# A hybrid encoder layer on eight cores: tile 3's work moved ahead of the lookups, the first owner's own dot ahead of its partner dot

## The chip, the cores and the metric

The kernel runs on the 8 cores of one Trainium2 chip, as one program per core with no traffic between the cores. The metric is the device time in microseconds (us) of the slowest core. Cores 0 to 3 are one die, cores 4 to 7 the other.

## What is computed

One layer of a streaming encoder for 256 tokens of 2048 features and 16 meta tokens: a projection, attention beside a short convolution, an output projection, and then the part that this case is about, a retrieval layer over 16384 single-neuron experts. For each token and each of 8 heads the 16 best experts are picked by their keys; each expert has a row `u` and a row `v` of 2048 numbers:

```python
idx = i1 * N_KEYS + i2                       # 16 experts a head and token
g = softmax(best_s)
a = gelu(einsum('thkd,td->thk', expert_u[idx], x))
return einsum('thk,thkd->td', g * a, expert_v[idx])
```

A residual and a layer norm end the layer.

## The kernel before

Each core owns 32 tokens and computes their output. Most of its time goes on reading weights and expert rows from HBM. A ring of 15 buffers in SBUF takes first the weights, in the order of a list on SyncE's queue, then the expert rows.

The 128 partitions stand for 32 tokens times 4 groups of heads. With 2 heads in a group and 16 experts a head there are 32 *tiles*: tile g holds, for each of the 128 pairs of token and group, one expert's rows `u` and `v` (16 KB together, 2 MB a tile). GpSimd gathers them with one indirect DMA a tile (line 417), into 7 pairs of ring buffers. A gather waits in GpSimd's order of issue: for its row numbers, and until TensorE's mix of the tile seven earlier has freed the pair (`used["v"]`).

Per tile, VectorE forms the dot of `u` with the token's row (`weigh`, line 1356), ScalarE applies the gelu and makes from it a 128 x 32 matrix of weights (`mix`), and TensorE multiplies it with `v` into the output rows in PSUM (`mix_rows`, lines 837 and 839). The last two tiles come in pieces.

Some experts are wanted twice in a core. A *lookup* on TensorE and VectorE (lines 769 and 1404) finds, for the tiles from 4 on, whether another pair of partition and tile wants the same expert. If so, the later one is skipped: its row number is set out of range, so that nothing is moved for it (tiles from 9 on). The earlier one, in an *owner* tile (4 to 26), works for its *partner* token too. An owner tile therefore needs a second dot, with the partner token's row (`weigh_for_partner`, line 1369), which TensorE must first lay out: `turn_token_rows` (line 797) turns one-hot rows, ScalarE copies them (`copy_token_rows`, line 1048), and `spread_partner_h1` (line 809) multiplies them with the tokens' rows into four PSUM banks. `turn_gates` (line 817) and `pick_gate` (line 1378) fetch the partner's gate, and `join_rows` (line 1386) adds the partner's weight to the mixing matrix.

Each engine runs its list in the order in which the code is written. Around the change the order is by hand. VectorE: dots of tiles 1 and 2, all lookup reads with the row numbers of tiles 9 on behind the first 23, the partners' tokens, the first token rows (line 1444), the dot of tile 3, then the first owner, tile 4: its partner dot into a spare buffer, so that `u` is kept, the other token rows, its own dot (line 1458), its gate, row numbers of the last two tiles (`late_rows`, lines 1461 to 1466), the joining. From tile 5 on: own dot, joining of the tile before, partner dot, gate. TensorE: lookups, mix of tile 2, turn of the first token rows, spread for tile 4, mix of tile 3, turn of its gates, turn of the next token rows, then per owner the spread for the next one, the turn of its gates, the mix. ScalarE: copy of the first token rows, `mix(3)`, copy of the next. Before the mix of tile 30, TensorE runs 12 filler instructions (line 866).

Of the kernel before, what the change touches and what calls it, by code (L numbers as in the profile page):

```python
# [22 lines left out]
ALU = mybir.AluOpType  # L23
# [133 lines left out]
def build(nc, x_all, early_in, rows_in, middle_in, weights, peer_uv, out):  # L157
    ctx = ExitStack()

    def sb(name, shape, dt=F32):  # L160
        return ctx.enter_context(nc.sbuf_tensor(name, shape, dt))

    def sem(name):
        return ctx.enter_context(nc.semaphore(name))

    with ctx:
# [36 lines left out]
        dot, acted = sb("dot", [P, TILES, 2]), sb("acted", [P, TILES, 2])  # L203
# [29 lines left out]
        h1_rows = rows_sb[:, 0:D]  # L233
# [32 lines left out]
        used = {kind: sem(f"{kind}_used") for kind in ("ch", "kvq", "uq", "b", "uk", "uv", "wo", "pq", "u", "v")}  # L266
# [33 lines left out]
        counted, count_ready, h1_copied = sem("counted"), sem("count_ready"), sem("h1_copied")  # L300
        keys_ready, keys_made = sem("keys_ready"), sem("keys_made")
        token_gates_parted, token_gates_turned = sem("token_gates_parted"), sem("token_gates_turned")
        gate_inverted, weighted, partner_read = sem("gate_inverted"), sem("weighted"), sem("partner_read")
        token_gates_copied, gates_turned = sem("token_gates_copied"), sem("gates_turned")
        partner_gated, partner_weighted = sem("partner_gated"), sem("partner_weighted")
        tabled, key1T_copied = sem("tabled"), sem("key1T_copied")
# [6 lines left out]
        def pair(g):  # L313
            lo = 2 * (g % PAIRS)
            return ring[:, lo:lo + 2, :].rearrange("p s n -> p (s n)")

        def slot(kind, k, width=D):
            if kind in ("u", "v"):
                return pair(k)[:, 0:D] if kind == "u" else pair(k)[:, D:2 * D]
            return ring[:, PLACE[kind, k] % RING, 0:width]  # L320

        spare_slot = ring[:, RING - 1, :]
# [23 lines left out]
        def wait_gathered(eng, g):  # L346
            eng.wait_ge(gathered[g % PAIRS], 16 * (g // PAIRS + 1))
# [91 lines left out]
        def _(pe):  # L439
# [360 lines left out]

            def spread_partner_h1(i):

                if i == 1:
                    pe.wait_ge(partner_read, 1)
                elif i:
                    pe.wait_ge(used["u"], OWNERS[i - 1] + 1)
                pe.wait_ge(token_rowsT_copied, 1 + next(n for n, turn in enumerate(TURNS) if i < turn[1]))
                for j in range(J):
                    last = mm(ps[4 + j][:, :], token_rowsT(i)[rows_of(j), :], h1_rows[rows_of(j), j * 512:(j + 1) * 512],  # L809
                              start=True, stop=True)  # L810
                last.then_inc(partner_h1_ready, 1)
# [8 lines left out]
            def mix_rows(g):  # L820

                if g in OWNERS:
                    i = OWNERS.index(g)
                    if i + 1 < N_OWNERS:
                        spread_partner_h1(i + 1)
                        turn_gates(i + 1)
                    if i % 4 == 1 and i // 4 + 2 < len(TURNS):
                        turn_token_rows(i // 4 + 2)
                    pe.wait_ge(mixing_joined, i + 1)
                else:  # L830
                    pe.wait_ge(mixing_ready, g + 1)
                if g in LATE:
                    pe.wait_ge(next_to_last_v_landed, 16)
                else:
                    wait_gathered(pe, g)
                for j in range(J):
                    mm(out_most[rows_of(j), :], mixing[:, g, :], v_part(g, j, 0, 3), start=False, stop=False)  # L837
                for j in range(J):
                    last = mm(out_rest[rows_of(j), :], mixing[:, g, :], v_part(g, j, 3, 1), start=False, stop=False)  # L839
                last.then_inc(used["v"], 1)  # L840
# [11 lines left out]
            for i in range(N_ENTRIES):  # L852
                look_up(i)
            mix_rows(2)

            pe.wait_ge(lookup_read, N_ENTRIES)
            turn_token_rows(0)
            spread_partner_h1(0)
            mix_rows(3)
            pe.wait_ge(token_gates_copied, 1)  # L860
            turn_gates(0)
            turn_token_rows(1)
# [7 lines left out]
            g = TILES - 1  # L870
# [16 lines left out]
        def _(act):  # L887
# [66 lines left out]
            for i in range(HPG):  # L954
                act.wait_ge(shifted, i + 1)
                nc.scalar.activation(prob[:, i, :], prob[:, i, :], ACT.Exp, bias=smx[:, i, 1:2], scale=SCALE,
                                     accum_out=smx[:, i, 2:3]).then_inc(exped, 1)
# [43 lines left out]
            def mix(g):  # L1001

                act.wait_ge(used["u"], g + 1)
                n = 2 if g in OWNERS else 1
                nc.scalar.activation(acted[:, g, 0:n], dot[:, g, 0:n], ACT.Gelu).then_inc(gelu_done, 1)  # L1005
                act.wait_ge(gelu_done, g + 1)
                if g in OWNERS:
                    act.wait_ge(partner_gated, g - OWNERS[0] + 1)
                    nc.scalar.activation(partner_weight[:, g:g + 1], acted[:, g, 1:2], ACT.Copy,
                                         scale=partner_gate[:, g:g + 1]).then_inc(partner_weighted, 1)  # L1010
                nc.scalar.activation(weight[:, g:g + 1], acted[:, g, 0:1], ACT.Copy, scale=gate[:, g:g + 1]
                                     ).then_inc(weighted, 1)
                act.wait_ge(weighted, g + 1)
                nc.scalar.activation(mixing[:, g, :], same_token[:, 0:T], ACT.Copy, scale=weight[:, g:g + 1]
                                     ).then_inc(mixing_ready, 1)
# [28 lines left out]
            def copy_token_rows(turn):  # L1044
                lo, hi = TURNS[turn]
                act.wait_ge(token_rows_turned, turn + 1)
                at = slice(lo % 4 * P, (lo % 4 + hi - lo) * P)
                nc.scalar.copy(wide_places[lo // 4][:, at], ps[2][:, at]).then_inc(token_rowsT_copied, 1)

            copy_token_rows(0)  # L1050
            mix(3)
            copy_token_rows(1)
            for g in range(OWNERS[0], TILES):
                mix(g)
                i = g - OWNERS[0]
# [7 lines left out]
        def _(dve):  # L1063
# [167 lines left out]
            for i in range(HPG):  # L1231
# [27 lines left out]
                                           scalar=rms[:, 4:5], in1=attn_g, op0=ALU.mult, op1=ALU.mult  # L1259
# [89 lines left out]
            def weigh(g):  # L1349

                if g in LATE:
                    dve.wait_ge(late_u_landed[g - LATE[0]], 16)
                else:
                    wait_gathered(dve, g)
                owner = g in OWNERS
                ins = nc.vector.scalar_tensor_tensor(  # L1356
                    out=spare_slot if owner else slot("u", g), in0=slot("u", g),
                    scalar=1.0 if g < KEPT else keep[:, g:g + 1], in1=h1_rows, op0=ALU.mult, op1=ALU.mult,
                    accum_out=dot[:, g, 0:1])
                if not owner:  # L1360
                    ins.then_inc(used["u"], 1)
                else:
                    step(ins)

            def weigh_for_partner(g, o, done):

                dve.wait_ge(partner_h1_ready, OWNERS.index(g) + 1)
                settle()
                nc.vector.scalar_tensor_tensor(  # L1369
                    out=o, in0=slot("u", g), scalar=1.0, in1=partner_h1, op0=ALU.mult, op1=ALU.mult,  # L1370
                    accum_out=dot[:, g, 1:2]).then_inc(done, 1)

            def pick_gate(g):
                i = OWNERS.index(g)
                dve.wait_ge(gates_turned, i + 1)
                if i >= 2:
                    dve.wait_ge(partner_gated, i - 1)
                nc.vector.scalar_tensor_tensor(
                    out=picked[:, i % 2, :], in0=iota, scalar=column[:, g:g + 1], in1=ps[3][:, 0:P],
                    op0=ALU.is_equal, op1=ALU.mult, accum_out=partner_gate[:, g:g + 1]).then_inc(partner_gated, 1)  # L1380
# [14 lines left out]
            invert_gate_sum(1)  # L1395
            weigh(1)
            weigh(2)

            def read_lookup(i):
                g = LOOKED_UP[i]  # L1400
# [11 lines left out]
            for i in range(TILES - KEPT):  # L1412
# [5 lines left out]
                     op0=ALU.is_ge, op1=ALU.mult))  # L1418
            link(stt(out=row_f[:, skippable], in0=skipped[:, skippable], scalar=float(N_KEYS * N_KEYS),
                     in1=row_f[:, skippable], op0=ALU.mult, op1=ALU.add))  # L1420
# [3 lines left out]
            for i in range(TILES - KEPT, N_ENTRIES):  # L1424
# [8 lines left out]
                     op0=ALU.is_lt, op1=ALU.mult))  # L1433
# [6 lines left out]
                     op0=ALU.add, op1=ALU.mult))  # L1440

            def make_token_rows(lo, hi):
# [3 lines left out]
                   ).then_inc(token_rows_ready, 1)  # L1446

            make_token_rows(0, 4)
            weigh(3)


            g = OWNERS[0]
            wait_gathered(dve, g)
            weigh_for_partner(g, spare_slot, partner_read)
            make_token_rows(4, N_OWNERS)
            step(ts(keep[:, skippable], skipped[:, skippable], -1.0, 1.0, ALU.mult, ALU.add))
            dve.wait_ge(partner_read, 1)
            nc.vector.scalar_tensor_tensor(out=slot("u", g), in0=slot("u", g), scalar=1.0, in1=h1_rows, op0=ALU.mult,
                                           op1=ALU.mult, accum_out=dot[:, g, 0:1]).then_inc(used["u"], 1)
            pick_gate(g)  # L1460
            step(ts(late_rows[:, 0:2], row_f[:, LATE[0]:TILES], 2.0, None, ALU.mult))
            step(ts(late_rows[:, 2:3], row_f[:, LATE[0]:LATE[1]], 2.0, 1.0, ALU.mult, ALU.add))
            step(ts(late_rows[:, 3:4], row_f[:, LATE[1]:TILES], 4.0, 2.0, ALU.mult, ALU.add))
# [88 lines left out]
```

## Time and profile before

| | us |
|---|---|
| median of 3 runs | 430.3 (427.9 to 432.01) |
| profiled execution | 428.41 |
| its span on the slowest core (core 5) | 426.5 |
| spans of the eight cores | 418.8 to 426.5 |

| engine, core 5 | busy us | share of the span |
|---|---|---|
| PE (TensorE matmul) | 334.8 | 78% |
| DVE (VectorE) | 222.8 | 52% |
| ACT (ScalarE) | 78.6 | 18% |
| POOL (GpSimd) | 56.3 | 13% |

The DMA queues moved 137.94 MB in the span, at a mean of 323 GB/s. PE, DVE, ACT, POOL are the engines in the rows below; L1356 is line 1356 of the kernel. A row's bracket tells how long the engine had been idle and what ended that. A busy share is a mean over stages with different limits: it does not say which wait ends last in one of them.

### The profile page before, as it was taken

The page shows a single profiled execution, that of the slowest core. Times are in us where ns is not written, and L with a number is a line of the kernel's source. Part 1 is how long each engine was busy: PE and PEld are TensorE (multiplying, and loading weights), DVE is VectorE, ACT ScalarE, POOL GpSimd, SP SyncE. Part 2 cuts the span into 40 slices and gives each one's busy share as a digit, 9 for nine tenths or more (in the row PEclk, how much of TensorE's full clock was granted, in tenths as well). Part 3 has the DMA queues.
Part 4 walks back from the last instruction along what each step waited for, and adds up shares of the span by engine and source line. Part 5 has one row for each costly group of instructions (what it writes and reads, how often), then busy time and mean ns, then how long its engine had stood idle before and what let it go on. Part 6 is the DMA issues. An engine that isn't in the chain of part 4 may idle for free.

```text
span 426.5 us, 5690 instructions; the slowest of 8 cores (418.8 to 426.5 us)
## 1 busy us (share of the span) xinstructions
PE 334.8 (78%) x2276; PEld 166.2 (39%) x2276; DVE 222.8 (52%) x508; ACT 78.6 (18%) x217; POOL 56.3 (13%) x44
## 2 busy tenths in 40 slices
PE   2999999999978899978787766877586786757545
PEld 1444444444434475214334654723242333323123
DVE  4434000000361310121094695989999999999572
ACT  2532000000412120000030325022121223121122
POOL 1000000000000000000005100010342334435300
PEclk9999999999988755887585676775967859686568
DMA  8999999999999999999999999999999999999930
GB/s 227 333 338 340 340 339 347 337 329 341 342 343 341 334 343 291 323 345 337 344 339 361 337 335 353 340 340 344 363 303 336 341 341 346 340 341 346 336 148 30
DMA packets 16251, 137.94 MB, mean 323 GB/s; under 512 B 2230, under 2 KB 2614, under 8 KB 4414
## 3 DMA queue, kind: packets, MB, share of 16 engines
q1 hardware_dynamic: 10832, 75.77, 52.5%
q0 software_dynamic: 5056, 61.43, 41.8%
q10 hardware_dynamic: 336, 0.37, 0.3%
q8 instruction: 18, 0.29, 0.3%
q14 instruction: 9, 0.07, 0.1%
HBM read 142.99 MB, written 0.26 MB: 336 GB/s over the span
## 4 chain that ended last, share of the span: by engine, by line
PE 50%; DMA 17%; issue 16%; DVE 14%; ACT 2%; DVEq 0%; ACTq 0%; POOLq 0%
DMA ring<-in_w_pq 9%; PE psum L490 7%; PE psum L498 7%; DMA ring<-in_peer_uv,rows 6%; PE psum L671 4%; PE psum L457 4%; DVE ring L1356 3%; PE psum L480 3%; PE psum L657 3%; DVE ring L1369 2%; PE psum L515 2%; PE psum L769 2%; DMA square<-in_rows 2%; PE psum L724 2%; PE psum L541 2%
## 5 line engine op out<-in xcount | busy, mean ns | idle before, releaser
L417 POOL DMA_INDIRECT ring<-in_peer_uv,rows x30 | 44.5, 1482 | 330.9 <-PE psum L724 224.2
L837 PE MATMUL psum<-ring,hT 128*32 128x384 f32 x248 | 36.1, 665 | 29.9 <-DVE hT L1386 19.1
L1356 DVE SCALAR_TENSOR_TENSOR ring<-ring,keep,rows_sb 128x2048 f32<-128x2048 f32 x23 | 54.0, 2349 | 7.3 <-DMA ring<-in_peer_uv,rows 7.3
L1369 DVE SCALAR_TENSOR_TENSOR ring<-ring,psum 128x2048 f32<-128x2048 f32 x23 | 52.6, 2289 | 1.1 <-issue 1.0
L1192 DVE COPY qp<-psum 128x512 f32<-128x512 f32 x1 | 0.7, 692 | 71.4 <-PE psum L515 71.4
L498 PE MATMUL psum<-ring,hT 128*128 128x512 f32 x64 | 34.9, 626 | 0.0
L490 PE MATMUL psum<-ring,hT 128*64 128x512 f32 x128 | 31.4, 636 | 0.0
L724 PE MATMUL psum<-ring,qpT 128*32 128x256 f32 x256 | 23.4, 519 | 10.0 <-DMA ring<-in_w_pq 9.3
L809 PE MATMUL psum<-rows_sb,ckv 32*128 32x512 f32 x96 | 18.5, 849 | 10.7 <-DVE ring L1369 9.7
L1356 DVE SCALAR_TENSOR_TENSOR ring<-ring,rows_sb 128x2048 f32<-128x2048 f32 x8 | 18.2, 2284 | 8.7 <-DMA ring<-in_peer_uv,rows 8.7
L1005 ACT ACTIVATE acted<-dot 128x2 f32<-128x2 f32 (+1 forms) x32 | 6.5, 204 | 87.2 <-DVE ring L1369 69.8
L457 PE MATMUL psum<-square,ckv 36*128 36x512 f32 (+1 forms) x18 | 15.3, 1044 | 7.9 <-DMA square<-in_rows 7.9
L837 PEld LDWEIGHTS psum<-ring,hT 128*32 128x32 f32 x248 | 6.1, 126 | 37.8 <-DVE hT L1386 23.7
L724 PEld LDWEIGHTS psum<-ring,qpT 128*32 128x32 f32 x256 | 9.4, 139 | 22.8 <-DMA ring<-in_w_pq 14.2
L500 PEld LDWEIGHTS psum<-ring,hT 128*128 128x128 f32 x64 | 12.2, 190 | 15.3 <-issue 15.3
L839 PEld LDWEIGHTS psum<-ring,hT 128*32 128x32 f32 x248 | 10.1, 142 | 19.4 <-issue 19.4
L809 PE MATMUL psum<-rows_sb,qp 32*128 32x512 f32 x64 | 12.9, 885 | 5.2 <-DVE ring L1369 5.2
L839 PE MATMUL psum<-ring,hT 128*32 128x128 f32 x248 | 16.2, 343 | 0.0
L490 PEld LDWEIGHTS psum<-ring,hT 128*64 128x64 f32 x128 | 9.0, 146 | 15.9 <-issue 15.4
L926 ACT COPY qp<-psum 128x448 f32<-128x448 f32 x1 | 0.5, 532 | 73.9 <-PE psum L515 73.9
L480 PE MATMUL psum<-early,ring 128*128 128x128 f32 (+1 forms) x48 | 13.4, 393 | 0.0
L498 PEld LDWEIGHTS psum<-ring,hT 128*128 128x128 f32 x64 | 9.7, 191 | 6.5 <-issue 6.5
(302 smaller groups left out, 497.3 us busy)
## 6 DMA issues: line engine op xcount, KB each, us to landing
ring<-in_w_ch SPq DMA_DIRECT2D x16, 1024.0 KB, 20.0
ring<-in_w_wo SPq DMA_DIRECT2D x16, 1024.0 KB, 26.3
ring<-in_w_pq SPq DMA_DIRECT2D x16, 1024.0 KB, 24.8
ring<-in_w_b SPq DMA_DIRECT2D x8, 1024.0 KB, 17.3
ring<-in_w_kvq SPq DMA_DIRECT2D x8, 960.0 KB, 19.4
ring<-in_w_uq SPq DMA_DIRECT2D x3, 768.0 KB, 15.5
ring<-in_x_all SPq DMA_DIRECT2D x2, 1024.0 KB, 9.3
ring<-in_w_uk SPq DMA_DIRECT2D x2, 1024.0 KB, 10.6
```

Source lines behind the costliest of these rows:

```text
L417: pool.indirect_dma_start(o, None, source, bass.IndirectOffsetOnAxis(ap=index, axis=0), bounds_check=pieces * N_KEYS * N_KEYS - 1, oob_is_ ...
L457: mm(ps[spread_banks[n]][:, 0:w], row_blocks[:, n * P:(n + 1) * P], row_chunks[:, 0:w], start=True, stop=True).then_inc(rows_spread, 1)
L480: last = nc.tensor.transpose(ps[4 + k % 4][:, lo:lo + n], slot("x", t)[0:n, k * P:(k + 1) * P], ident[0:n, 0:n])
L490: last = mm(ps[which][rows_of(g, 64), :], hT[:, k, 0:64], ch_part(k, which, g), start=k == 0, stop=k == KT - 1)
L498: mm(ps[4 + t][:, :], hT[:, k, t * P:(t + 1) * P], kvq_part(k, 0, KV_RANK), start=k == 0, stop=k == KT - 1)
L671: last = mm(ps[1][rows_of(j), :], stat, slot("wo", n)[:, j * W:(j + 1) * W], start=False, stop=n == KT - 1)
L724: last = mm(ps[batch][rows_of(j), 0:2 * D_HALF], h1T[:, k % J, (k // J) * T:(k // J + 1) * T], w[:, kk, j], start=k == 0, stop=k == KT - 1)
L809: last = mm(ps[4 + j][:, :], token_rowsT(i)[rows_of(j), :], h1_rows[rows_of(j), j * 512:(j + 1) * 512], start=True, stop=True)
L837: mm(out_most[rows_of(j), :], mixing[:, g, :], v_part(g, j, 0, 3), start=False, stop=False)
L839: last = mm(out_rest[rows_of(j), :], mixing[:, g, :], v_part(g, j, 3, 1), start=False, stop=False)
L1356: ins = nc.vector.scalar_tensor_tensor(out=spare_slot if owner else slot("u", g), in0=slot("u", g), scalar=1.0 if g < KEPT else keep[:, g: ...
L1369: nc.vector.scalar_tensor_tensor(out=o, in0=slot("u", g), scalar=1.0, in1=partner_h1, op0=ALU.mult, op1=ALU.mult, accum_out=dot[:, g, 1:2] ...
```

## The change

The dot, the mixing weights and the mix of tile 3 are moved: on VectorE ahead of the lookup reads, on ScalarE ahead of the copy of the first token rows, on TensorE ahead of their turn. The first owner (tile 4) now runs like the other owners: own dot first, into the spare buffer, in the place where tile 3's dot stood, then the partner dot into its own buffer, its gate, and only then the other token rows. The semaphore `partner_read` goes; the spread for the second owner waits for `used["u"]` like the later ones.

```diff
--- before.py
+++ after.py
@@ -300,7 +300,7 @@
         counted, count_ready, h1_copied = sem("counted"), sem("count_ready"), sem("h1_copied")
         keys_ready, keys_made = sem("keys_ready"), sem("keys_made")
         token_gates_parted, token_gates_turned = sem("token_gates_parted"), sem("token_gates_turned")
-        gate_inverted, weighted, partner_read = sem("gate_inverted"), sem("weighted"), sem("partner_read")
+        gate_inverted, weighted = sem("gate_inverted"), sem("weighted")
         token_gates_copied, gates_turned = sem("token_gates_copied"), sem("gates_turned")
         partner_gated, partner_weighted = sem("partner_gated"), sem("partner_weighted")
         tabled, key1T_copied = sem("tabled"), sem("key1T_copied")
@@ -800,9 +800,7 @@
 
             def spread_partner_h1(i):
 
-                if i == 1:
-                    pe.wait_ge(partner_read, 1)
-                elif i:
+                if i:
                     pe.wait_ge(used["u"], OWNERS[i - 1] + 1)
                 pe.wait_ge(token_rowsT_copied, 1 + next(n for n, turn in enumerate(TURNS) if i < turn[1]))
                 for j in range(J):
@@ -852,11 +850,11 @@
             for i in range(N_ENTRIES):
                 look_up(i)
             mix_rows(2)
+            mix_rows(3)
 
             pe.wait_ge(lookup_read, N_ENTRIES)
             turn_token_rows(0)
             spread_partner_h1(0)
-            mix_rows(3)
             pe.wait_ge(token_gates_copied, 1)
             turn_gates(0)
             turn_token_rows(1)
@@ -1047,8 +1045,8 @@
                 at = slice(lo % 4 * P, (lo % 4 + hi - lo) * P)
                 nc.scalar.copy(wide_places[lo // 4][:, at], ps[2][:, at]).then_inc(token_rowsT_copied, 1)
 
+            mix(3)
             copy_token_rows(0)
-            mix(3)
             copy_token_rows(1)
             for g in range(OWNERS[0], TILES):
                 mix(g)
@@ -1395,6 +1393,7 @@
             invert_gate_sum(1)
             weigh(1)
             weigh(2)
+            weigh(3)
 
             def read_lookup(i):
                 g = LOOKED_UP[i]
@@ -1446,18 +1445,14 @@
                    ).then_inc(token_rows_ready, 1)
 
             make_token_rows(0, 4)
-            weigh(3)
 
 
             g = OWNERS[0]
-            wait_gathered(dve, g)
-            weigh_for_partner(g, spare_slot, partner_read)
+            weigh(g)
+            weigh_for_partner(g, slot("u", g), used["u"])
+            pick_gate(g)
             make_token_rows(4, N_OWNERS)
             step(ts(keep[:, skippable], skipped[:, skippable], -1.0, 1.0, ALU.mult, ALU.add))
-            dve.wait_ge(partner_read, 1)
-            nc.vector.scalar_tensor_tensor(out=slot("u", g), in0=slot("u", g), scalar=1.0, in1=h1_rows, op0=ALU.mult,
-                                           op1=ALU.mult, accum_out=dot[:, g, 0:1]).then_inc(used["u"], 1)
-            pick_gate(g)
             step(ts(late_rows[:, 0:2], row_f[:, LATE[0]:TILES], 2.0, None, ALU.mult))
             step(ts(late_rows[:, 2:3], row_f[:, LATE[0]:LATE[1]], 2.0, 1.0, ALU.mult, ALU.add))
             step(ts(late_rows[:, 3:4], row_f[:, LATE[1]:TILES], 4.0, 2.0, ALU.mult, ALU.add))
```

## Rows read from the trace of the kernel before

**Rows 1.** The cores: span, mean granted clock.

```profile
core 4: 424.6 us, clock 0.785
core 5: 426.5 us, clock 0.788
```

**Rows 2.** The page's slices: DMA busy share in tenths.

```profile
DMA  8999999999999999999999999999999999999930
```

**Rows 3.** Chain that ended last, from 380 us: start us, us, what.

```profile
380.95 27.70 DMA ring<-in_peer_uv,rows
...
408.68 2.37 DVE ring L1356 x2
...
413.94 4.97 PE psum L866 x12
...
420.63 0.57 DVE own_stats L1481
```

**Rows 4.** Waits on core 7, 255 to 425 us: total, times, longest.

```profile
DVE ring L1356 <- DMA ring<-in_peer_uv,rows: 2.4, 1, 2.4
```

**Rows 5.** VectorE on core 5 by time: start us, us, instruction, idle before.

```profile
265.92 0.35 DVE L1404 SCALAR_TENSOR_TENSOR own_h<-count,key,psum 128x128 f32<-128x128 f32 x1 [4.20 <-PE psum L769]
...
277.58 2.28 DVE L1356 SCALAR_TENSOR_TENSOR ring<-ring,rows_sb 128x2048 f32<-128x2048 f32 x1
...
280.87 2.29 DVE L1369 SCALAR_TENSOR_TENSOR ring<-ring,psum 128x2048 f32<-128x2048 f32 x1 [1.00 <-issue]
...
283.87 2.28 DVE L1458 SCALAR_TENSOR_TENSOR ring<-ring,rows_sb 128x2048 f32<-128x2048 f32 x1
...
287.46 0.25 DVE L1386 SCALAR_TENSOR_TENSOR hT<-qpT,partner_weight,hT 128x32 f32<-128x32 f32 x1 [0.58 <-ACT hT L1014]
```

**Rows 6.** TensorE on core 5 by time.

```profile
277.81 0.47 PE L797 MATMUL psum<-early,qpT 128*32 128x128 f32 x8 [2.64 <-DVE qpT L1444]
278.66 2.09 PE L809 MATMUL psum<-rows_sb,ckv 32*128 32x512 f32 x8 [0.37 <-ACT ckv L1048]
280.85 1.34 PE L837 MATMUL psum<-ring,hT 128*32 128x384 f32 x8
...
282.38 0.55 PE L817 MATMUL psum<-own_h,ckv 32*128 32x128 f32 x2
```

**Rows 7.** ScalarE on core 5 by time.

```profile
278.34 0.27 ACT L1048 COPY ckv<-psum 128x128 f32<-128x128 f32 x1 [11.80 <-PE psum L797]
```

**Rows 8.** GpSimd on core 5 by time: gathers 9 to 12.

```profile
276.05 0.99 POOL L417 DMA_INDIRECT ring<-in_peer_uv,rows  x1 [9.51 <-PE psum L839]
283.28 1.46 POOL L417 DMA_INDIRECT ring<-in_peer_uv,rows  x1 [6.24 <-PE psum L839]
290.01 0.99 POOL L417 DMA_INDIRECT ring<-in_peer_uv,rows  x1 [5.27 <-PE psum L839]
299.27 1.27 POOL L417 DMA_INDIRECT ring<-in_peer_uv,rows  x1 [8.27 <-PE psum L839]
```

**Rows 9.** Tile 3's gather on core 5: issue and time to landing.

```profile
L417 POOL DMA_INDIRECT ring<-in_peer_uv,rows x1: 1007/1007/1007, 227.6 to 227.6; - x1
...
DMA to landing us min/median/max: 27.9/27.9/27.9
```

**Rows 10.** Two windows of core 4; last: granted clock, DMA share, GB/s.

```profile
300.00:320.00 20.00, 12.69 (x142) 6.33 (x137) 20.00 (x29) 4.60 (x17) 5.72 (x5) 0.91 0.88 279
320.00:400.00 80.00, 54.35 (x498) 24.64 (x502) 79.62 (x115) 18.12 (x69) 31.85 (x19) 0.75 0.99 342
```

**Rows 11.** The same windows of core 5.

```profile
300.00:320.00 20.00, 13.38 (x143) 6.59 (x147) 20.00 (x29) 4.61 (x17) 7.45 (x5) 0.83 0.99 331
320.00:400.00 80.00, 54.75 (x494) 24.39 (x486) 78.16 (x110) 17.73 (x67) 32.31 (x20) 0.73 0.99 341
```

**Rows 12.** Windows of core 5's tail.

```profile
416.00:418.00 2.00, 2.00 (x6) 1.55 (x6) 0.00 (x0) 1.82 (x3) 0.00 (x0) 0.50 0.05 18
...
419.00:420.60 1.60, 1.60 (x40) 0.96 (x32) 0.00 (x0) 0.00 (x0) 0.00 (x0) 1.00 0.04 10
```

## The prediction

> **What bounds the kernel now.** I read four views in this order. First the spans of the cores: the slowest, core 5, sets the time, at 426.5 us; core 4, its neighbour, is at 424.6 [rows 1]. The profiled execution took 428.41 us, so 1.9 us lie around the span; it is 1.9 us under the median of 430.3, and the three runs spread over 4.1 us. I make the sum against 428.41 and carry the difference over to the median.
>
> Second the row of DMA by slices: the reader is to see nine tenths or more in every slice from the second to the thirty-eighth [rows 2]. Whatever the engines do, the transfers run almost without a rest until some 20 us before the end.
>
> Third the chain that ended last, from 380 us on: the gather of tile 29 is issued at 380.95 and is 27.70 us under way. VectorE's dot of that tile starts at 408.68, in the instant of its landing, and what follows (a mix, 4.97 us of TensorE's filler matmuls, the last two mixes, the norm) is a fixed tail [rows 3]. Further up that chain is VectorE's, with two dots of 2.3 us for each owner tile. That is the trap of this profile: VectorE is the busier engine there, but it catches up with the transfers before the end. Core 7's VectorE, which waits least of the eight for a gathered tile between 255 and 425 us, still waits 2.4 us [rows 4].
>
> Fourth the stretch around the change on core 5, engine by engine [rows 5 to 8], for what moves.
>
> **The change part by part.**
>
> *Tile 3's dot moves ahead of the lookup reads.* It is one instruction of 2.28 us (277.58). VectorE idles 4.20 us after tile 2's dot, from 261.7 until TensorE's first lookup releases the read at 265.92 [rows 5]. The dot fits with 1.9 us to spare. Its data are there: tile 3's gather was issued at 227.6 and landed 27.9 us later, at 255.5 [rows 9]. So it costs nothing; if it had to stand in the lookups' way it would cost up to 2.3.
>
> *Tile 3's gelu and mixing weights on ScalarE* move ahead of the copy of the turned token rows. ScalarE idles 11.80 us ahead of that copy [rows 7], room for three small activations. Free; without that idle time the copy would be late by their length, which lies inside the 1.3 us from an owner's last dot to the joining (below).
>
> *Tile 3's mix on TensorE* moves ahead of the turning of the token rows. It takes 1.5 us, from 280.85 to the gates' turn at 282.38. TensorE idles 2.64 us ahead of that turning, with nothing to do until VectorE has made the rows [rows 6]. Free, with 1.1 us to spare.
>
> *The first owner's own dot* moves ahead of its partner dot. Before, tile 3's dot filled the time in which TensorE turns and spreads the partner rows, VectorE waited 1.00 us, then came the partner dot at 280.87 for 2.29 us, 0.7 us of token rows and keep flags, and the own dot at 283.87 for 2.28 us. Small steps (gate pick, late rows) ran to 286.88, VectorE idled 0.58 us for ScalarE, and the joining came at 287.46 [rows 5]. After, the own dot stands where tile 3's stood. The partner dot starts at about 280.9 as before, since the spread still runs from 278.66 for 2.09 us [rows 6], and ends at 283.16. Behind it come the small steps (286.15 to 286.88, 0.7 us) and the token rows (0.7 us), to 284.6. ScalarE needs 1.3 us from the owner's last dot to the joining (286.15 to 287.46), now hidden behind these steps. The joining moves from 287.46 to 284.6: the own dot's 2.28 and the 0.58 are gone from the path. **VectorE's work is ahead by 2.8 us from here on.**
>
> *The wait taken out and the one put in.* The spread for the second owner waited for the partner dot by a semaphore of its own; now it waits for the same dot by the count of used tiles, at 283.16 as before: no new delay. Queued behind it on TensorE are the gates' turn and tile 4's mix, which waits for the joining at 284.6 anyway. The gate pick, now ahead of the token rows on VectorE, needs the first turn of the gates. That takes 0.55 us [rows 6] and now comes right behind the spread, so it is over by 281.3, ahead of 283.16.
>
> *The gathers.* GpSimd's queue moves too, though no line of it changes: a gather waits until the mix of the tile seven earlier has freed its pair. Gather 10 went out at 283.28, behind tile 3's mix; now that mix is over before 277.8, so gather 10 can follow gather 9 (276.05) at about 277.3, 6 us earlier. Gathers 11 and 12 (290.01 and 299.27 [rows 8]) and the later ones come 2.8 us earlier.
>
> **What becomes of the 2.8 us.** The tail waits for transfers, and an earlier issue into a full queue does not land earlier: gather 29, issued at 378.2 instead of 380.95, only waits longer. A gain is left where the transfers ran dry. I find one such place: gather 12 came 9.3 us behind gather 11. On core 4 the DMA share from 300 to 320 us is 0.88, and the rate 279 GB/s against 342 from 320 to 400: (342 - 279) x 20 / 342 = 3.7 us of transfers missing [rows 10]. On core 5 the rates are 331 and 341, 0.6 us [rows 11]. Gather 10, 6 us sooner, and gather 12, 2.8 us sooner, should fill the hole. What filling it is worth at the end has not been seen, so I bound it: from 0 (what landed last was never held up there) to 3.7 (a core like core 4 is the slowest and gets all of it back). I take core 5's 0.6, since core 5 set the time. The sum: 428.4 - 0.6 = 427.8 us for the profiled execution, and 430.3 - 0.6 = **429.7 us** for the median.
>
> **The rivals.**
>
> *The cores of a pair share the hole.* While core 4 lacked data, core 5 may have run faster, so that its own rate hides a loss. The pair's shortfall is (341 + 342 - 331 - 279) x 20 / 683 = 2.1 us, and the time 428.2. For it: core 5 lost little while its neighbour stood. Against it: core 5's rate does not rise over its 341 in these 20 us. The Trainium skill (HBM Reference, Specifications) says that two cores of a domain share its bandwidth and that a core streaming alone goes above its share; by that rule the 2.1 would hold. Windows of 20 us neither show nor exclude it.
>
> *The face value.* If VectorE's chain set the end, the whole 2.8 us would come out: 427.5. For it speaks the middle of the chain of waits, against it the DMA row and the waits at the end on every core [rows 2 to 4].
>
> *Slower: TensorE's clock in the tail.* VectorE, ahead by 2.8 us, waits longer for the last tiles, and TensorE with it. In the tail the granted clock is 0.50, the 1.2 GHz level, while the filler runs (416 to 418), after a stretch in which TensorE had waited for tile 29; for the last two mixes it is 1.00, the 2.4 GHz level [rows 12]. These mixes take 1.7 us, from the filler's end at 418.91 to the statistics at 420.63 [rows 3]. If the filler no longer lifted the clock, they would take twice that, and the time would be 430.3 + 1.7 = 432.0. It decides from the point at which the clock rises later than the filler ends; now it has risen when the mixes run. The Trainium skill (TensorE: Matmul & The Clock Gate, section What's actually happening) says that the array falls to half clock when idle and that activity releases it; the two windows agree with that. Against this rival: tile 29's mix and the filler are the same work, started by the same landing.
>
> *The change doesn't do what it says.* If tile 3's dot were held up on a core, the lookups would be late by up to 2.3 us, and of the 2.8 only 0.5 would be left to VectorE: 430.3.
>
> **How the numbers follow.** Chances: forecast (a gain of 0 to 1.2 us) 0.58, the pair's hole 0.14, face value or core 4's 3.7 us 0.10, slower tail 0.12, no effect 0.06. All lie within 1% (4.3 us, about what a measurement of this kernel can tell from no change); what is beyond comes from a case plus the spread of the runs, 427.9 to 432.0 for one kernel. Faster by over 1% needs the 3.7 us and a low draw: 0.07. Slower by over 1% needs the slow tail and a high draw: 0.05. Same: 0.88. The range reaches from the whole hole, 430.3 - 3.7 = 426.6, less 0.9 for the draw, to the slow tail, 432.0, plus 0.5: 425.7 to 432.5.
>
> **What would show it.** In the changed profile: a dot of 2.28 us between tile 2's dot and the first lookup read, that read still released by TensorE; tile 3's mix ahead of the token rows' turn; the first owner's joining some 7 us behind the start of the dot that fills the spread, instead of 9.9 (277.58 to 287.46); gather 10 right behind gather 9; a DMA share near 1 from 300 to 320 us on core 4; longer waits of VectorE for gathers at the end; and a chain that still ends in tile 29's landing. I am wrong if that landing moves by 2 us or more on the slowest core, or if the tail behind it changes its length.

## The result, and the profile after

The changed kernel takes 427.94 us (median of 8 runs, 426.96 to 428.73); the kernel before, run beside it, took 430.72 (427.9 to 432.01). The ratio is 0.9938 with a 95% interval of 0.9915 to 0.9961: 2.7 us less, between 1.7 and 3.7. The time lies within 1% and within the range; it lies 1.8 us under the 429.7 forecast.

The profiled execution after took 428.03 us, near that of before (428.41), which was a quick one of its kernel: seven of the eight executions timed beside the changed kernel took longer. So the two traces show what moved; how much the time fell is in the many runs.

First the work that was moved, on core 5, as in [rows 5 to 8]. VectorE, by time (start us, us, instruction, idle time before it in brackets):

```profile
259.23 2.28 DVE L1354 SCALAR_TENSOR_TENSOR ring<-ring,rows_sb 128x2048 f32<-128x2048 f32 x1
261.44 2.28 DVE L1354 SCALAR_TENSOR_TENSOR ring<-ring,rows_sb 128x2048 f32<-128x2048 f32 x1
...
265.08 0.35 DVE L1403 SCALAR_TENSOR_TENSOR own_h<-count,key,psum 128x128 f32<-128x128 f32 x1 [1.35 <-PE psum L769]
...
276.54 2.28 DVE L1354 SCALAR_TENSOR_TENSOR ring<-ring,rows_sb 128x2048 f32<-128x2048 f32 x1
279.72 2.29 DVE L1367 SCALAR_TENSOR_TENSOR ring<-ring,psum 128x2048 f32<-128x2048 f32 x1 [0.89 <-PE psum L807]
...
283.48 0.25 DVE L1384 SCALAR_TENSOR_TENSOR hT<-qpT,partner_weight,hT 128x32 f32<-128x32 f32 x1
```

Tile 3's dot (261.44) stands behind tile 2's, and the first lookup read behind it still waits for TensorE: of the 4.20 us of idle time 1.35 are left. The own dot (276.54) fills the time of the spread. The joining comes 6.94 us after that dot's start, where it came 9.88 us after the start of the dot that stood there before [rows 5], with no wait for ScalarE.

TensorE on core 5, tile 3's mix and what follows it, to be held against [rows 6]:

```profile
272.76 0.85 PE L835 MATMUL psum<-ring,hT 128*32 128x384 f32 x8
...
276.77 0.43 PE L797 MATMUL psum<-early,qpT 128*32 128x128 f32 x8 [2.07 <-DVE qpT L1443]
277.57 2.09 PE L807 MATMUL psum<-rows_sb,ckv 32*128 32x512 f32 x8 [0.37 <-ACT ckv L1046]
...
282.19 2.09 PE L807 MATMUL psum<-rows_sb,ckv 32*128 32x512 f32 x8 [0.69 <-ACT ckv L1046]
284.03 0.63 PE L815 MATMUL psum<-own_h,ckv 32*128 32x128 f32 x2
284.58 1.51 PE L835 MATMUL psum<-ring,hT 128*32 128x384 f32 x8
```

The mix fits ahead of the turning, which still waits 2.07 us for VectorE. Tile 4's mix (284.58) starts 1.1 us behind the start of the joining (283.48), where it was 0.3 us in the kernel before (287.76, 287.46): the spread for the second owner and the turn of its gates now stand in its way. Of the eight cores core 3 shows the same, the other six do not. GpSimd on core 5, gathers 9 to 13, against [rows 8]:

```profile
274.71 0.99 POOL L417 DMA_INDIRECT ring<-in_peer_uv,rows  x1 [9.01 <-PE psum L837]
275.97 0.99 POOL L417 DMA_INDIRECT ring<-in_peer_uv,rows  x1 [0.27 <-issue]
287.34 0.99 POOL L417 DMA_INDIRECT ring<-in_peer_uv,rows  x1 [10.38 <-PE psum L837]
295.30 1.27 POOL L417 DMA_INDIRECT ring<-in_peer_uv,rows  x1 [6.97 <-PE psum L837]
297.83 0.98 POOL L417 DMA_INDIRECT ring<-in_peer_uv,rows  x1 [1.26 <-PE psum L837]
```

Gather 10 follows gather 9 by 1.26 us instead of 7.23, and gather 12 by 20.59 instead of 23.22. The mean of the eight cores for gather 12 is 20.2 after 22.8; for gather 11 it is 11.3 after 14.2.

The transfers of core 4 in the windows of [rows 10]; the last two columns are the DMA share and GB/s:

```profile
300.00:320.00 20.00, 13.09 (x136) 6.51 (x136) 20.00 (x29) 4.60 (x17) 7.21 (x4) 0.83 1.00 335
320.00:400.00 80.00, 54.88 (x488) 24.43 (x492) 75.55 (x109) 17.54 (x66) 31.73 (x18) 0.71 0.99 341
```

Share 0.88 and 279 GB/s have become 1.00 and 335: core 4's hole is gone; the largest is now core 0's, 2.5 us. Over all eight cores, what is missing against 342 GB/s between 300 and 320 us fell from 1.5 us to 0.9 on the mean.

The end of the chain, now that of core 1 (start us, us, what), and VectorE's wait for gathered tiles on core 7 (total, times, longest), which answer to [rows 3, 4]:

```profile
380.94 27.48 DMA ring<-in_peer_uv,rows
...
408.45 2.37 DVE ring L1354 x2
...
413.72 4.90 PE psum L864 x12
...
420.34 0.57 DVE own_stats L1476
```

```profile
DVE ring L1354 <- DMA ring<-in_peer_uv,rows: 4.7, 2, 3.1
```

The chain still ends in tile 29's landing, with the same tail behind it. Core 7 waits 4.7 us instead of 2.4; the mean of the eight cores went from 4.95 to 7.26, so VectorE gives back 2.3 of its 2.8 us in waits.

### The profile page after: what moved, and what is told of

Read it like the earlier page. It is cut to its first block, busy times and chain, and to the rows that moved or that the text cites. A ratio compares the mean times of both kernels' runs of the same rounds, so it can differ in the third digit from the quotient of the medians.

```text
span 426.2 us, 5690 instructions; the slowest of 8 cores (423.4 to 426.2 us)
## 1 busy us (share of the span) xinstructions
PE 331.9 (78%) x2276; PEld 165.3 (39%) x2276; DVE 222.8 (52%) x508; ACT 78.4 (18%) x217; POOL 53.8 (13%) x44
## 4 chain that ended last, share of the span: by engine, by line
PE 46%; issue 18%; DMA 17%; DVE 14%; SPq 3%; ACT 2%; DVEq 0%; ACTq 0%; POOLq 0%
DMA ring<-in_w_pq 9%; PE psum L490 7%; PE psum L498 7%; DMA ring<-in_peer_uv,rows 6%; PE psum L671 4%; PE psum L457 4%; DVE ring L1354 3%; PE psum L480 3%; PE psum L657 3%; SPq L394 3%; DVE ring L1367 2%; PE psum L515 2%; PE psum L541 2%; PE psum L628 1%; DMA square<-in_rows 1%
## 5 line engine op out<-in xcount | busy, mean ns | idle before, releaser
L417 POOL DMA_INDIRECT ring<-in_peer_uv,rows x30 | 41.1, 1371 | 334.3 <-PE psum L724 226.5
L835 PE MATMUL psum<-ring,hT 128*32 128x384 f32 x248 | 35.2, 649 | 31.3 <-DVE hT L1384 19.8
L1190 DVE COPY qp<-psum 128x512 f32<-128x512 f32 x1 | 0.7, 691 | 71.6 <-PE psum L515 71.6
L1354 DVE SCALAR_TENSOR_TENSOR ring<-ring,rows_sb 128x2048 f32<-128x2048 f32 x9 | 20.4, 2285 | 9.3 <-DMA ring<-in_peer_uv,rows 9.3
L500 PEld LDWEIGHTS psum<-ring,hT 128*128 128x128 f32 x64 | 12.2, 190 | 15.3 <-issue 15.3
L807 PE MATMUL psum<-rows_sb,qp 32*128 32x512 f32 x64 | 11.7, 812 | 7.0 <-DVE ring L1367 7.0
## 6 DMA issues: line engine op xcount, KB each, us to landing
ring<-in_w_b SPq DMA_DIRECT2D x8, 1024.0 KB, 18.5
```

The lines of the kernel that those rows point to most:

```text
L417: pool.indirect_dma_start(o, None, source, bass.IndirectOffsetOnAxis(ap=index, axis=0), bounds_check=pieces * N_KEYS * N_KEYS - 1, oob_is_ ...
L1354: ins = nc.vector.scalar_tensor_tensor(out=spare_slot if owner else slot("u", g), in0=slot("u", g), scalar=1.0 if g < KEPT else keep[:, g: ...
```

## The experiments

The ratio is to the kernel before, run on the same chip in the same rounds. The columns on gathers and on the hole are means over the eight cores of each kernel's profile. *Missing* is 20 us x (342 - rate) / 342 for the window from 300 to 320 us, *largest* that of the core that lacks most (from rates before rounding).

| kernel | ratio (95%) | gather 12 behind 9, us | behind gather 0 | missing, mean | largest |
|---|---|---|---|---|---|
| before | - | 22.8 | 74.9 | 1.5 | 3.7 |
| before again | 0.9994 (0.9965 to 1.0023) | 22.8 | 75.0 | 1.5 | 4.4 |
| changed | 0.9938 (0.9915 to 0.9961) | 20.2 | 73.0 | 0.9 | 2.5 |
| changed again | 0.9936 (0.9912 to 0.9961) | 19.7 | 71.6 | 0.4 | 1.1 |
| extra dot late | 0.9948 (0.9920 to 0.9976) | 19.8 | 71.4 | 0.2 | 0.3 |
| extra dot early | 0.9958 (0.9930 to 0.9987) | 21.6 | 73.7 | 1.1 | 3.5 |
| tile 3's mix late | 0.9955 (0.9929 to 0.9982) | 21.3 | 73.2 | 0.5 | 1.9 |
| both late | 1.0015 (0.9992 to 1.0039) | 23.7 | 77.6 | 3.2 | 5.9 |
| tile 3 alone | 0.9991 (0.9960 to 1.0023) | 22.4 | 76.5 | 2.1 | 4.1 |
| changed, turn behind | 0.9963 (0.9938 to 0.9987) | 18.5 | 72.1 | 0.6 | 2.7 |
| before, turn behind | 0.9988 (0.9958 to 1.0018) | 22.1 | 74.7 | 2.1 | 5.0 |
| both late, twice | 1.0090 (1.0057 to 1.0123) | 26.4 | 78.2 | 4.0 | 6.8 |
| gather 12 held | 0.9981 (0.9951 to 1.0012) | 22.7 | 75.5 | 1.6 | 4.9 |
| gather 20 held | 0.9914 (0.9880 to 0.9949) | 19.8 | 73.3 | 0.7 | 1.5 |

Two theories stood against each other. By the first (theory 1), the time came out of the hole in the transfers near 300 us, through the earlier gathers (11 and 12; by theory 1b gather 10 alone). By the rival, the face value (theory 2), VectorE's lead itself shortened the end. Theory 3, that the gain comes from something else in the change, was added with the run that has both delays.

**The kernel before and the changed kernel again**, no edit; what the others are held against.

> The kernel before, unchanged, for a second profile of it: the first profiled execution (428.4 us) was among the quickest of its eight. Theory 1 (the transfers' hole near 300 us): ratio 1.00 to the kernel before within 0.3%, and on the cores that end last a rate from 300 to 320 us of 290 to 320 GB/s against some 342 later, that is 1 to 3 us of transfers missing. Theory 2 (VectorE's lead counts at face value): the same ratio, but the rate from 300 to 320 us need not be low, and on the slowest core VectorE does not wait for the last gathers.

> The changed kernel once more, on the same chip as its neighbours, as their yardstick and for a second profile. All theories: 0.994, from 0.991 to 0.997. Theory 1: mean rate of the eight cores from 300 to 320 us of 325 to 340 GB/s, against 316 in both profiles of the kernel before.

Both repeat: 0.9994 and 0.9936. The second profile of before shows what the first did not. Its slowest core is core 4, and it is the one with the hole:

```profile
core 4: 425.1 us, clock 0.824
```

```profile
300.00:320.00 20.00, 14.54 (x146) 6.60 (x146) 20.00 (x29) 4.82 (x18) 9.33 (x5) 0.83 0.86 266
320.00:400.00 80.00, 52.72 (x495) 23.94 (x494) 80.00 (x113) 17.73 (x67) 30.61 (x19) 0.80 1.00 344
```

At 266 GB/s it lacks 4.4 us of transfers in those 20 us.

**An extra dot of 2.3 us on VectorE**, late (ahead of tile 18's dot) and early (right behind the first owner's joining). Its result is not used.

```diff
+            def extra_dot():
+                settle()
+                link(nc.vector.scalar_tensor_tensor(out=spare_slot, in0=spare_slot, scalar=1.0, in1=h1_rows, ...))
...
+            extra_dot()          # early
...
             for g in range(OWNERS[1], TILES):
+                if g == 18:
+                    extra_dot()  # late
                 weigh(g)
```

> The changed kernel with the same extra dot ahead of tile 18's dot, some 60 us behind the hole. Theory 1 and 1b: 0.994 to the kernel before, 428 us, since VectorE only waits 2.3 us less for the last gathers. Theory 2, face value: 2.3 us lost, 0.999, 430.2 us.

> The changed kernel with one more dot of 2.3 us on VectorE (its result is not used) right behind the first owner's joining: gather 10 keeps its 6 us, all later gathers lose the lead of 2.8 us but for 0.5. Theory 1, the lead of gathers 11 and 12 fills the hole: the gain is lost, ratio to the kernel before 0.996 to 1.000, some 430 us, and the hole is back. Theory 1b, gather 10 alone fills it: 0.994, 428 us. Theory 2, face value: 2.3 us are lost, 0.999.

The late dot takes almost all of VectorE's lead away ahead of the end, and the gain stays: 0.9948. The face value falls. The wait for gathered tiles on core 5 absorbs the dot (11.1 us of such waits in the changed kernel, 8.2 here):

```profile
DVE ring L1354 <- DMA ring<-in_peer_uv,rows: 11.1, 9, 3.3
```

```profile
DVE ring L1354 <- DMA ring<-in_peer_uv,rows: 8.2, 6, 3.3
```

The early dot was to leave gather 12 a lead of 0.5 us; it left 1.2 (21.6 behind gather 9, from 22.8). With 0.9958 it is not told apart from the changed kernel by its interval, and decides little.

**Gather 10 late again**: tile 3's mix back behind the spread, alone, and then with the early dot (both late).

```diff
             mix_rows(2)
-            mix_rows(3)
...
             spread_partner_h1(0)
+            mix_rows(3)
```

> The changed kernel with tile 3's mix put back behind the spread of the first partner rows on TensorE: gather 10 is issued some 6 us later again, VectorE keeps its lead. Theory 1 (gathers 11 and 12): 0.994, 428 us. Theory 1b (gather 10): the gain is lost, 0.998 to 1.000. Theory 2: 0.994.

> The changed kernel with both: the extra dot of 2.3 us (result unused) behind the first owner's joining and tile 3's mix behind the spread, so that gather 10 and the gathers from 11 on are issued within half a microsecond of the kernel before; the new order of the first owner's dots stays. Theory 1, the gain is the hole and either lead alone fills it (as the delayed kernels kept the gain with one of the two): ratio 0.998 to 1.001, and the mean rate from 300 to 320 us back at some 316 GB/s. Theory 3, the gain comes from something else that the kernels with one delay share (the order on TensorE and VectorE, one semaphore less): 0.995 to 0.996.

Without the early gather 10 the gain stays (0.9955); with gather 12 late too it is gone (1.0015). The hole is then deeper than in the kernel before (3.2 us on the mean, from 1.5, at 288 GB/s and not the 316 expected), and the time is not clear of it; the interval reaches up to 0.4%, 1.7 us. Core 3 is then the slowest, and it has the hole:

```profile
300.00:320.00 20.00, 14.00 (x152) 6.54 (x144) 20.00 (x29) 5.10 (x18) 6.94 (x4) 0.83 0.75 242
```

From these two I took it that either lead, gather 10's or gather 12's, fills the hole.

**Tile 3's part of the change alone**, on the kernel before: its dot, weights and mix early, the owner's own dot where it was.

```diff
             weigh(2)
+            weigh(3)
...
             make_token_rows(0, 4)
-            weigh(3)
...
             mix_rows(2)
+            mix_rows(3)
...
             spread_partner_h1(0)
-            mix_rows(3)
...
+            mix(3)
             copy_token_rows(0)
-            mix(3)
```

> The kernel before with half of the change: tile 3's dot, weights and mix stand ahead of the lookups and the partner spread, the first owner stays as it was (partner dot, rows, own dot). Gather 10 comes 6 us sooner, VectorE has no lead. Theory 1 (either lead fills the hole): 0.993 to 0.997 to the kernel before. Face value of VectorE's lead: 1.000.

This missed: 0.9991, no gain, and with it fell the theory that either lead is enough. GpSimd on core 2, the slowest, gathers 9 to 12, and that core's rate:

```profile
278.37 0.99 POOL L417 DMA_INDIRECT ring<-in_peer_uv,rows  x1 [9.62 <-PE psum L839]
279.67 0.99 POOL L417 DMA_INDIRECT ring<-in_peer_uv,rows  x1 [0.30 <-issue]
292.85 0.99 POOL L417 DMA_INDIRECT ring<-in_peer_uv,rows  x1 [12.19 <-PE psum L839]
301.60 1.27 POOL L417 DMA_INDIRECT ring<-in_peer_uv,rows  x1 [7.77 <-PE psum L839]
```

```profile
300.00:320.00 20.00, 14.64 (x156) 7.31 (x149) 19.98 (x29) 4.86 (x19) 6.08 (x4) 0.80 0.82 271
```

Gather 10 is out early, but 11 and 12 are no sooner, and the queue runs dry while it waits for gather 12: an early transfer ahead of a late one is only done sooner. In this profile gather 9 itself comes 54.1 us after gather 0 on the mean, 2 us later than in the kernel before, so a part of its hole is not the edit's; the 0.9991 is from all its runs. The theory became: what counts is when gather 12 is issued, counted from gather 0, from which the queue has been running.

**The turn of the next token rows behind the owner's mix**, to bring gather 12 forward by another way; in the changed kernel and in the one before.

```diff
-                    if i % 4 == 1 and i // 4 + 2 < len(TURNS):
-                        turn_token_rows(i // 4 + 2)
                     pe.wait_ge(mixing_joined, i + 1)
...
                 last.then_inc(used["v"], 1)
+                if g in OWNERS:
+                    i = OWNERS.index(g)
+                    if i % 4 == 1 and i // 4 + 2 < len(TURNS):
+                        turn_token_rows(i // 4 + 2)
```

> The changed kernel with the turn of the next token rows put behind the owner's mix on TensorE, not ahead of it, so that gather 12 (and every fourth after it) is issued some 2 us sooner. Theory 1: what is left of the hole closes, mean rate 335 to 342 GB/s, ratio to the kernel before 0.990 to 0.994. Theory 3: no change to the changed kernel, 0.994 to 0.996.

> The kernel before with that one edit alone: VectorE has no lead and tile 3 stays where it was, only gather 12 comes some 2 us sooner. Theory 1: most of the gain is had without the change, ratio 0.994 to 0.997, and the rate from 300 to 320 us rises. Theory 3: no gain, 0.999 to 1.001.

It brings gather 12 forward by 1 to 2 us in the changed kernel, counted from gather 9 (gather 13 stays where it was), and by 0.7 in the one before, of the 2 expected. The ratios, 0.9963 and 0.9988, both miss theory 1's ranges, and neither is told apart from the kernel it was made from. This does not speak for theory 1; nor does it refute it, since in the kernel with the hole the gather moved by little.

**Both late, with a second extra dot.**

```diff
+            extra_dot()
+            extra_dot()
```

> The kernel of the run with both delays, with a second extra dot of 2.3 us behind the first, so that the gathers from 11 on are issued 2.3 us later than in the kernel before. Theory 1: the hole grows on every core by up to 2.3 us and the time with it, ratio 1.004 to 1.010, mean rate from 300 to 320 us below 288 GB/s. If the time is not tied to the hole: 1.000 to 1.002.

1.0090: with gather 12 later still, the kernel is slower than before. The slowest core:

```profile
300.00:320.00 20.00, 14.39 (x156) 6.37 (x148) 20.00 (x29) 5.10 (x18) 6.64 (x4) 0.82 0.72 232
```

**One gather held, nothing else.** In the changed kernel gather 12 alone waits for one mix more; as a control, gather 20 does. No instruction of VectorE, ScalarE or TensorE differs.

```diff
                 wait_pair_free(pool, g)
+                if g == 12:      # or 20
+                    pool.wait_ge(used["v"], g - PAIRS + 2)
```

> The changed kernel with one wait more on GpSimd: gather 12 goes out only when tile 6 is mixed, not tile 5, some 2.5 us later, together with gather 13. No instruction of VectorE, ScalarE or TensorE changes. Theory 1, sharpened (the hole follows gather 12's issue, counted from gather 0; 74.9 us in the kernel before, 71.6 to 73.0 in the changed one): it comes to 74 to 76 us, the mean transfer missing from 300 to 320 us is again 1.5 us and more, and the gain is lost, ratio 0.997 to 1.000. Theory 3, the gain is not gather 12's: 0.993 to 0.995.

> The control: the changed kernel with the same kind of wait on gather 20, held for one tile more (some 5 us) at a point where transfers are queued deeper. Theory 1: no effect, ratio 0.992 to 0.996. If any late gather costs its delay: up to 1.005.

With gather 12 held the gain is gone (0.9981, 1 in the interval; the changed kernel's 0.9936 is not). With gather 20 held it stays (0.9914). Core 0 of the first, gathers 11 to 13, and its rate:

```profile
289.24 1.12 POOL L417 DMA_INDIRECT ring<-in_peer_uv,rows  x1 [8.28 <-PE psum L839]
301.44 0.99 POOL L417 DMA_INDIRECT ring<-in_peer_uv,rows  x1 [11.09 <-PE psum L839]
302.74 2.27 POOL L417 DMA_INDIRECT ring<-in_peer_uv,rows  x1 [0.30 <-issue]
```

```profile
300.00:320.00 20.00, 13.31 (x143) 6.24 (x136) 20.00 (x29) 4.61 (x17) 8.06 (x5) 0.82 0.82 258
```

Core 0 of the second, gathers 19 and 20, and its rate:

```profile
329.94 0.99 POOL L417 DMA_INDIRECT ring<-in_peer_uv,rows  x1 [1.25 <-PE psum L839]
340.76 2.77 POOL L417 DMA_INDIRECT ring<-in_peer_uv,rows  x1 [9.84 <-PE psum L839]
```

```profile
340.00:360.00 20.00, 13.85 (x139) 6.47 (x139) 20.00 (x31) 4.65 (x18) 10.54 (x6) 0.80 0.99 342
```

The two gaps in the issues are nearly alike, 12.2 and 10.8 us. Around gather 12 the rate drops to 258 GB/s; around gather 20 it stays at 342. What was still queued makes the difference: the time from issue to landing of gather 11 in the first, and of gather 19 in the second:

```profile
DMA to landing us min/median/max: 15.1/15.1/15.1
```

```profile
DMA to landing us min/median/max: 18.9/18.9/18.9
```

Gather 11 has landed 2.9 us after gather 12 is issued (289.24 + 15.1, from 301.44); gather 19 lands 8.1 us after the issue of gather 20 (329.94 + 18.9, from 340.76). VectorE's lead, whole in both up to the held gather, pays nothing by itself.

**All profiles together.** The 14 profiles have 112 records of a core. Sorted by when gather 12 was issued, counted from gather 0:

| gather 12, us after gather 0 | records | missing, 300 to 320 us | mean span |
|---|---|---|---|
| under 73 | 36 | 0.23 us | 421.6 us |
| 73 to 75 | 33 | 0.88 us | 421.7 us |
| 75 to 77 | 24 | 1.84 us | 423.2 us |
| 77 and over | 19 | 4.28 us | 425.2 us |

A least-squares fit of the span, with a constant for each core (missing taken from 295 to 325 us), gives 0.99 us of longer span for each us that the core itself lacks, and 0.15 us of shorter span for each us that its neighbour lacks, both with a standard error of 0.07. A fit shows what goes together; that gather 12's issue is the cause is shown by holding it.

## Why the prediction was right or wrong

**What bounds the kernel** held: the transfers. The chain ends in tile 29's landing, and VectorE's lead of 2.8 us went into longer waits. That the lead has no value of its own is shown by the late dot and by the held gather 12.

**The moved work** held but for one wait: tile 3's dot, weights and mix are hidden, with 1.35 us left on VectorE (forecast 1.9) and 2.07 on TensorE (forecast 1.1); the joining is 6.94 us behind the dot that fills the spread (forecast some 7). What missed is that tile 4's mix "waits for the joining at 284.6 anyway": the prediction's own times put the spread and the gates' turn ahead of it to 283.16 + 2.09 + 0.55 = 285.8. On core 5 the mix came 0.8 us later behind the joining than before. It did not take away gather 12's lead.

**The gathers** held for 11 and 12 on the mean (20.2 us behind gather 9 for gather 12, from 22.8, so 2.6 of the forecast 2.8) and missed in one thing: gather 10's 6 us, counted as filling the hole beside it, are worth nothing alone (tile 3 alone, 0.9991), and the gain stays without them (0.9955).

**What filling the hole is worth** is the step that failed: "I take core 5's 0.6, since core 5 set the time". The mechanism was the one named, and the term of the sum came out at 2.7 us (1.7 to 3.7) instead of 0.6. The case that had a chance of 0.58, a gain of 0 to 1.2 us, did not come; the measured gain lies between the pair's hole and core 4's 3.7 us, which had 0.24 together with the face value. That the time lies in the range is due to the range, which had the whole hole in it. The step read the price from the core that happened to be slowest in one profile. In the five profiles with gather 12 as late as before and about the time of before (before twice, tile 3 alone, before with the turn behind, gather 12 held), the core that lacks most is the slowest in four, with 4.1 to 5.0 us missing; the one exception is the profile that I had, in which core 5 was slowest with 0.6 missing. The largest hole of these five is 4.4 us on the mean; that of the seven that keep the gain is 1.9 (2.5, 1.1, 0.3, 3.5, 1.9, 2.7, 1.5). The difference is 2.5 us, at some 1.0 each about the measured gain. The slowest cores' own lack gives the same: 3.8 us on the mean in the five, 1.3 in the seven. This is an estimate made after the result, from one profile a kernel; in the seven the slowest core is the one that lacks most in two only. Core 4's 3.7 us, my upper bound, was the row to stay near: with such holes the slowest of the eight cores is mostly one that has a large hole, and a remainder stays.

**The rivals.** The *face value* gives nearly the measured size (2.8) and is refuted by the late dot and the held gather. *The cores of a pair share the hole* gives nearly the size too (2.1), but not by its mechanism: in the fit a us that the neighbour lacks shortens a core's own span by 0.15 us, not by a half. The Trainium skill (HBM Reference, Specifications) says that a core streaming alone goes above its share of the domain's bandwidth; a window of before in which one neighbour lacks data agrees for 10 us (last section); in the fit over whole kernels little of it is left. *The slower tail* did not come: from the filler's end to the statistics it takes 1.72 us (413.72 + 4.90 to 420.34), as before, and core 5's granted clock stands at 1.00, the 2.4 GHz level, when the last mixes run behind the filler:

```profile
419.00:420.60 1.60, 1.38 (x36) 0.83 (x28) 0.37 (x1) 0.00 (x0) 0.00 (x0) 1.00 0.00 0
```

*The change doesn't do what it says* is refuted by the order of the instructions.

**The mark that I set for being wrong**, tile 29's landing 2 us earlier on the slowest core, was not reached in the profile after (408.42, from 408.65). One profile could not show it: the slowest core's landing is at 405.2 us with gather 20 held and at 408.8 with gather 12 held, two kernels whose medians are 3.6 us apart. On the mean it is at 409.1 us in the five profiles above and at 407.3 in the seven, 1.8 us earlier. The mark was ill chosen: a gain that comes out of the transfers moves this landing by as much, so it would have been reached by the mechanism that the prediction named.

**Open.** Gather 9 comes 50 to 60 us after gather 0, by core and execution, and with it gather 12; where that spread comes from was not tried. None of the variants is shown to beat the changed kernel.

## What to carry to other kernels

In a loop fed by a full queue of transfers, look for the place where the next issue comes so late that what is queued runs out; in this kernel the engine's lead was worth what it took out of that hole, and nothing elsewhere. Price the hole on the cores that have it, over several executions, and not on the core that was slowest in one profile. To test it, hold that one issue back and leave all other work as it is, with the same hold elsewhere as the control.

## What was not expected of the hardware

In the profile of before, core 0 moved 397 GB/s from 300 to 310 us while core 1, its neighbour, fell to 277. The two cores in turn:

```profile
300.00:310.00 10.00, 7.01 (x52) 2.90 (x51) 10.00 (x15) 2.15 (x10) 1.40 (x2) 0.68 1.01 397
310.00:320.00 10.00, 6.35 (x93) 3.46 (x86) 10.00 (x15) 2.70 (x10) 4.40 (x3) 0.98 0.97 295
```

```profile
300.00:310.00 10.00, 6.57 (x68) 3.01 (x64) 10.00 (x15) 2.24 (x10) 2.74 (x3) 0.83 0.82 277
310.00:320.00 10.00, 7.70 (x92) 3.52 (x85) 10.00 (x15) 2.70 (x11) 6.86 (x3) 0.83 1.00 306
```

So a core can go well above the 341 and 342 GB/s of [rows 10, 11]. Ten us later core 0 is itself under 300, and over the 20 us it moved (397 + 295) / 2 = 346 GB/s: of what its neighbour left it had kept next to nothing, as the 0.15 of the fit has it. In the 14 profiles a core goes above 360 GB/s in nine of the 224 windows of 10 us from 300 to 320 us, and in each of the nine its neighbour is under 300; but of the 25 windows with the neighbour under 290 only eight show it. Why it fell back was not tried.
